# Expert products of a hybrid S5/RWKV-7 step on one core: from seven column groups of 512 to two halves of four 448-column chunks

**Trace summary.** One profiled execution on the slowest core, in us unless ns is written; L12 is line 12 of the kernel. 1 busy time (PEld: TensorE's weight loads), 2 busy tenths in 40 slices (PEclk: granted clock), 3 DMA queues, 4 the chain that ended last, 5 costly groups with the idle time before them and its releaser, 6 DMA issues.

```text
span 2138.6 us, 79758 instructions
## 1 busy us (share of the span) xinstructions
PE 1919.6 (90%) x37566; PEld 1625.6 (76%) x37566; DVE 541.2 (25%) x1076; ACT 348.6 (16%) x632; POOL 44.9 (2%) x58
## 2 busy tenths in 40 slices
PE   8999988999999999879888888988889888889887
PEld 6877967999977789668767767677777677677775
DVE  7384454455344745420000000000000000000011
ACT  2233212434212142111010010000100100100001
POOL 0000000000000000000000000000000000000000
PEclk9999999999999999979999999999999999999999
DMA  8421034445333300527888988978888888889883
GB/s 325 127 82 61 3 120 189 150 166 178 138 118 101 109 34 3 203 104 286 308 322 299 336 310 303 336 285 306 309 302 334 292 304 317 313 325 345 338 305 121
DMA packets 70356, 476.17 MB, mean 223 GB/s; under 512 B 8976, under 2 KB 11184, under 8 KB 14808
## 3 DMA queue, kind: packets, MB, share of 16 engines
q1 hardware_dynamic: 65312, 451.27, 56.8%
q0 software_dynamic: 4416, 18.65, 2.8%
q10 hardware_dynamic: 304, 1.08, 0.1%
HBM read 462.87 MB, written 10.25 MB: 221 GB/s over the span
## 4 chain that ended last, share of the span: by engine, by line
PE 47%; issue 7%; DVE 0%; DMA 0%; ACT 0%; DVEq 0%
PE bank L456 46%; PE bank L1269 1%; PE bank L1177 0%; PE bank L1188 0%; DMA arena<-tokens_dram,token_i 0%; DVE arena L1714 0%; DVE x L2329 0%; DVE rstd L1712 0%; ACT arena L1317 0%; ACT rstd L1317 0%; DVEq L141 0%; DVE arena L2385 0%
## 5 line engine op out<-in xcount | busy, mean ns | idle before, releaser
L456 PE MATMUL bank<-ring,arena 128*32 128x128 f32 (+2 forms) x27040 | 980.0, 302 | 151.2 <-issue 150.0
L456 PEld LDWEIGHTS bank<-ring,arena 128*32 128x32 f32 (+1 forms) x27040 | 811.0, 113 | 297.2 <-issue 201.7
L456 PE MATMUL bank<-arena,ring 128*128 128x280 f32 (+2 forms) x1856 | 432.7, 395 | 18.7 <-DVE arena L1941 7.8
L456 PEld LDWEIGHTS bank<-arena,ring 128*128 128x128 f32 (+1 forms) x1856 | 339.8, 192 | 97.8 <-issue 22.1
L1317 ACT ACTIVATE arena<-bank 128x384 f32<-128x384 f32 (+11 forms) x367 | 155.7, 454 | 1403.4 <-PE bank L456 1272.1
L2338 DVE TENSOR_TENSOR arena<-arena,bank 128x384 f32<-128x384 f32 x56 | 31.0, 554 | 1013.0 <-PE bank L456 1013.0
L456 PE MATMUL bank<-arena 64*64 64x64 f32 (+17 forms) x4688 | 161.2, 235 | 12.3 <-ACT arena L1317 5.4
L456 PEld LDWEIGHTS bank<-arena 64*64 64x64 f32 (+8 forms) x4688 | 137.3, 132 | 35.4 <-issue 23.1
L456 PE MATMUL bank<-h_hi,fw_hi 128*128 128x280 f32 x352 | 104.1, 296 | 5.1 <-DVE h_lo L2214 5.1
L456 PE MATMUL bank<-h_lo,fw_hi 128*128 128x280 f32 x352 | 103.6, 294 | 0.0
L456 PE MATMUL bank<-h_hi,w_lo 128*128 128x280 f32 x352 | 103.4, 294 | 0.0
(11 more groups left out here) (248 smaller groups left out, 941.1 us busy)
## 6 DMA issues: line engine op xcount, KB each, us to landing
ring<-wstream_dram SPq DMA_DIRECT2D x427, 1024.0 KB, 5.6
parts_dram<-zeros_dram POOLq DMA_DIRECT2D x1, 2112.0 KB, 14.0
s<-s_dram POOLq DMA_DIRECT2D x2, 1024.0 KB, 13.8
o_rw_dram<-s POOLq DMA_DIRECT2D x2, 1024.0 KB, 12.5
arena<-parts_dram POOLq DMA_DIRECT2D x2, 1024.0 KB, 11.0
x<-x_dram SPq DMA_DIRECT2D x2, 560.0 KB, 4.7
y_dram<-arena SPq DMA_DIRECT2D x4, 264.0 KB, 2.2
arena<-s_b_dram POOLq DMA_DIRECT2D x2, 512.0 KB, 6.5
```

Of the source, the lines that this page charges most:

```text
L456: return nc.tensor.matmul(out, lhsT, rhs, start=start, stop=stop, **k)
```

**Starting point.**

- time, median of 3 runs: 2148.05 us (2143.42 to 2160.5)
- the profiled execution's own time: 2140.49 us
- its span: 2138.6 us
- PE busy (matmul): 1919.6 us, 90%, 37566 records
- PEld busy (weight load): 1625.6 us, 76%
- DVE, ACT, POOL busy: 541.2, 348.6, 44.9 us
- DMA over the span: 476.17 MB, mean 223 GB/s

**Computes.**

```python
def swiglu(h, w1, w3, w2):
    return (jax.nn.silu(h @ w1) * (h @ w3)) @ w2

def moe_ffn(h, w_router, w1, w3, w2):          # h: 280 tokens x 1024; w1, w3: 8 x 1024 x 3584; w2: 8 x 3584 x 1024
    logits = (h @ w_router).astype(jnp.float32)
    top_v, top_i = lax.top_k(logits, TOP_K)    # 2 of 8 experts
    gates = jax.nn.softmax(top_v, axis=-1)
    combine = jnp.sum(jax.nn.one_hot(top_i, N_EXPERTS, dtype=jnp.float32) * gates[..., None], axis=-2)
    ...
    for e in range(N_EXPERTS):
        out = out + combine[..., e:e + 1] * swiglu(h, w1[e], w3[e], w2[e])
    return out

# trunk, per layer l of 2 (float32 throughout)
h = rmsnorm(x, norm_mix[l]); proj = h @ w_in[l]
ya = s5_branch(...); yb = rwkv7_branch(...)
x = x + (sigmoid(g_a) * ya + sigmoid(g_b) * yb) @ w_out[l]
h2 = rmsnorm(x, norm_ffn[l])
x = x + (swiglu(h2, ...) if l % 2 == 0 else moe_ffn(h2, ...))
y = rmsnorm(x, norm_final)
```

**Patch.** The experts' weights get a stream of their own, in slots of 128 x 1792 (0.92 MB), 48 per expert, through the same memory as a ring of eight. The 3584 features are taken as two halves. In a half, w1 fills banks 0 to 2 (one for each group of 32 tokens) and w3 banks 3 to 5, each product streaming 448 columns into a quarter of a bank's partitions: 384 such products per expert. The w2 products stay 336 of 256 columns, all behind both halves. SiLU, multiplication and the transposes come per half and per group of tokens, in six pieces of 448 columns and the 21 transposes of 128 columns in two batches. The banks of gathering, selecting and combining are moved accordingly, and so are the places in the order of products at which these run.

```diff
-FW = 512
-NG = DE // FW
 CAP = 96
 GT = 32
 NJ = CAP // GT
-WC = FW // 4
+NQ = P // GT
+SG = 2
+WC = DE // SG // NQ
+NB = DE // NQ // P
+SB = (3, 4)
+DQ = D // NQ
...
+ESLOT = NQ * WC
+ERING = RING * SLOT // ESLOT
+S_UP, S_DOWN = 2 * SG * DC, DE * D // P // ESLOT
+S_EXPERT = S_UP + S_DOWN
...
+def up_slot(s, kind, q):
+    return (2 * s + kind) * DC + q
+
+
+def down_at(c, q):
+    b = NQ * c + q
+    n = ESLOT // DQ
+    return S_UP + b // n, b % n * DQ
+
+
+LIST = up_slot(0, 1, 4)
+TURN_0 = up_slot(1, 0, 2)
+TURN_1, TURN_SEL, TURN_GATHERED = 6, 8, 12
+COMBINE = {16 + i: (2 * i, 2 * i + 1) for i in range(4)}
...
-        act_e, sil_e = ar(23872, NJ * P), ar(24256, NJ * P)
-        at = ar(24640, 2, NJ, P)
+        act_e, sil_e = ar(0, NJ, SG * WC), ar(2688, NJ, WC)
+        at = ar(4032, NB, NJ, P)
...
+            for s in range(ERING):
+                sp.wait_ge(S["weights_used"], S_DENSE - RING + ((s + 1) * ESLOT - 1) // SLOT + 1)
+                sp.dma_start(eslot(s), a["estream"][s]).then_inc(eslot_in[s], 16)
+            with sp.Fori(1, E * S_EXPERT // ERING) as r:
+                for s in range(ERING):
+                    sp.wait_ge(S["weights_used"], r * ERING + (S_DENSE + s - ERING + 1))
+                    sp.dma_start(eslot(s), a["estream"][bass.ds(r * ERING + s, 1)].rearrange("o p n -> (o p) n"))\
+                        .then_inc(eslot_in[s], 16)
...
+            def expert_arrived(i, n):
+                pe.wait_ge(eslot_in[n % ERING], (i * (S_EXPERT // ERING) + (n // ERING + 1)) * 16 + eslot_from[n % ERING])
+
+            def up_products(i, s, kind, q):
+
+                n = up_slot(s, kind, q)
+                expert_arrived(i, n)
+                w = eslot(n).rearrange("p (k m) -> p k m", k=NQ)
+                for j in range(NJ):
+                    for k in range(NQ):
+                        last = mm(pools[NJ * kind + j][quarter(k), 0:WC], he[:, q, quarter(j)], w[:, k, :], q == 0, q == DC - 1)
+                last.then_inc(S["weights_used"], 1)
+
+            def turn_act(i, s):
+
+                pe.wait_ge(S["eup_act"], i * (SG * NJ) + (s + 1) * NJ)
+                b0 = SB[0] * s
+                for j in range(NJ):
+                    for b in range(SB[s]):
+                        last = nc.tensor.transpose(pools[NJ * (1 - s) + j][:, b * P:(b + 1) * P], act_e[:, j, (b0 + b) * P:(b0 + b + 1) * P],
+                                                   ident[:])
+                    last.then_inc(S["et_ps"], 1)
+
+            def down_products(i, c):
+
+                b, part = c // NQ, c % NQ
+                if c == 0:
+                    pe.wait_ge(S["y_row_out"], i + 1)
+                if c == NQ * SB[0]:
+                    pe.wait_ge(S["et_out"], i * (SG * NJ) + SG * NJ)
+                for q in (0, NQ - 1):
+                    if down_at(c, q)[1] == 0 or q and down_at(c, q)[1] < q * DQ:
+                        expert_arrived(i, down_at(c, q)[0])
+                for t in range(NJ):
+                    for q in range(NQ):
+                        n, at_ = down_at(c, q)
+                        last = mm(pools[6 + t // 2][quarter(q), t % 2 * DQ:t % 2 * DQ + DQ], at[:, b, t, quarter(part)],
+                                  eslot(n)[:, at_:at_ + DQ], c == 0 and t != 1, c == NB * NQ - 1, skip_group_check=True)
+                if any(down_at(c, q)[1] + DQ == ESLOT for q in range(NQ)):
+                    last.then_inc(S["weights_used"], 1)
+
             def expert(i, last_of=None):
 
-                for n, (kind, g, part) in enumerate(ORDER):
-                    pe.wait_ge(slot_in[n % RING], (i * (S_EXPERT // RING) + (S_DENSE // RING + n // RING + 1)) * 16)
-                    if n == 0:
-                        pe.wait_ge(S["he_out"], i * 2 + 2)
-                    if kind == "w1" and part == 0:
-
-                        pe.wait_ge(S["eup_silu"], i * NG + (g + 1))
-                    if kind == "w3" and part == 0:
-
-                        pe.wait_ge(S["eup_act"], i * NG + (g + 1))
-                    if kind != "w2":
-                        w = slot(n).rearrange("p (k m) -> p k m", k=4)
-                        for c in range(4):
-                            q = 4 * part + c
-                            for j in range(NJ):
-                                for k in range(4):
-                                    last = mm(pools[0 if kind == "w1" else 1][quarter(k), j * WC:(j + 1) * WC], he[:, q, quarter(j)],
-                                              w[:, c, k * WC:(k + 1) * WC], q == 0 and j == 0, q == DC - 1, skip_group_check=True)
-                    else:
-                        if part == 0:
-                            pe.wait_ge(S["et_out"], i * NG + (g + 1))
-                            if g == 0:
-                                pe.wait_ge(S["y_row_out"], i + 1)
-                        w = slot(n).rearrange("p (j m) -> p j m", j=2)
-                        for j in range(2):
-                            b = 2 * part + j
-                            for t in range(NJ):
-                                for k in range(4):
-                                    last = mm(pools[4 + t // 2][quarter(k), t % 2 * 256:t % 2 * 256 + 256], at[:, g % 2, t, quarter(b)],
-                                              w[:, j, k * 256:(k + 1) * 256], g == 0 and b == 0 and t != 1, g == NG - 1 and b == 3,
-                                              skip_group_check=True)
-                    last.then_inc(S["weights_used"], 1)
-                    if n in TURN:
-                        gt = TURN[n]
-                        pe.wait_ge(S["eup_act"], i * NG + (gt + 2))
-                        if gt:
-                            pe.wait_ge(S["et_out"], i * NG + gt)
-                        for t in range(NJ):
-                            last = nc.tensor.transpose(pools[2][:, t * P:(t + 1) * P], act_e[:, t * P:(t + 1) * P], ident[:])
-                        last.then_inc(S["et_ps"], 1)
+                pe.wait_ge(S["he_out"], i * 2 + 2)
+                for s in range(SG):
+                    for kind in range(2):
+                        if s:
+                            if kind == 0:
+                                pe.wait_ge(S["eup_silu"], i * (SG * NJ) + NJ)
+                            else:
+                                pe.wait_ge(S["et_out"], i * (SG * NJ) + NJ)
+                        for q in range(DC):
+                            up_products(i, s, kind, q)
+                            n = up_slot(s, kind, q)
+                            if n == LIST and last_of is None:
+                                list_slots(i + 1)
+                            if n == TURN_0:
+                                turn_act(i, 0)
+                for c in range(NB * NQ):
+                    down_products(i, c)
+                    if c == TURN_1:
+                        turn_act(i, 1)
                     if last_of is None:
-                        if n == LIST:
-                            list_slots(i + 1)
-                        if n == TURN_GATHERED:
+                        if c == TURN_GATHERED:
                             turn_gathered(i + 1)
...
-            def silu_out(i, g):
-                used(i, SLOT_OF["w1", g, 1] + 1)
-                ac.wait_ge(S["eup_act"], i * NG + (g + 1))
-                fn(sil_e, pools[0][:, 0:NJ * WC], ACT.Silu).then_inc(S["eup_silu"], 1)
-
-            def turned_out(i, g):
-                ac.wait_ge(S["et_ps"], i * NG + (g + 1))
-                fn(at[:, g % 2], pools[2][:, 0:NJ * P].rearrange("p (t b) -> p t b", t=NJ), ACT.Identity).then_inc(S["et_out"], 1)
+            def silu_out(i, s):
+                used(i, up_slot(s, 0, DC - 1) + 1)
+                ac.wait_ge(S["eup_act"], i * (SG * NJ) + s * NJ)
+                for j in range(NJ):
+                    fn(sil_e[:, j], pools[j][:, 0:WC], ACT.Silu).then_inc(S["eup_silu"], 1)
+
+            def turned_out(i, s):
+                for j in range(NJ):
+                    ac.wait_ge(S["et_ps"], i * (SG * NJ) + (s * NJ + j + 1))
+                    src = pools[NJ * (1 - s) + j][:, 0:SB[s] * P].rearrange("p (b t) -> p b t", b=SB[s])
+                    fn(at[:, SB[0] * s:SB[0] * s + SB[s], j], src, ACT.Identity).then_inc(S["et_out"], 1)
 
             def expert(i, last_of=None):
                 row_out(i, "y_row_out")
                 weight_out(i)
                 silu_out(i, 0)
-                for g in range(1, NG):
-                    silu_out(i, g)
-                    turned_out(i, g - 1)
-                    if g == 3 and last_of is not None:
-                        sel_out(last_of)
+                turned_out(i, 0)
+                silu_out(i, 1)
+                turned_out(i, 1)
...
-            def act_out(i, g):
-                dve.wait_ge(S["eup_silu"], i * NG + (g + 2))
-                dve.wait_ge(S["weights_used"], i * S_EXPERT + (S_DENSE + SLOT_OF["w3", g, 1] + 1))
```

(139 more changed lines are left out.)

**Effect.** The kernel after takes 1935.54 us (median of 4 runs, 1929.73 to 1937.6), the kernel before 2147.47 us (median of 4).

What follows compares the result with a forecast made beforehand. The prediction took TensorE as the limit before and the weights' stream after: 126 us per expert, 998 us for eight against 1136, saving about 136 us. It forecast 2012 us, range 1982 to 2055.

Steps and rivals of the forecast that it cites:

- the stream's ceiling: In the experts' weight stream: at most 360 GB/s, so an expert's 45.5 MB take 126 us and become the limit.
- TensorE's sum: In the experts after the change: about 74 us for 384 products, 37 for w2, some 5 for transposes and lists, about 116.
- the gaps go with the number of instructions: TensorE's waits without a releaser in the experts, 113.4 us over 840, about 19 per expert, were expected mostly gone.
- 142: Time of one expert in the kernel before, in us, read from the timeline; eight take about 1136 us.
- The windows ... extrapolate to 370 to 380 GB/s at a full share; I allow 360: Weight stream: from 303 GB/s at share 0.82 and 334 at 0.88, with the allowance for a slot's shorter rows.
- the 126 us that capped the saving at 136 us: Weight-stream time per expert for 45.5 MB at 360 GB/s, limiting the saving TensorE alone would give, 180 us and more.
- 126 x 8 - 20 + 10 against 1136: Eight experts' stream, less 20 us for the ring's starting content, plus 10 for ramp and tail: 998 us, against 1136 before.
- SyncE's wait for used slots: In the experts before, SyncE's queue waited 689.8 of 840 us for used slots, taken to show TensorE sets the pace.
- cost of shorter rows: In the new slots' stream: 360 GB/s allowed against 370 to 380; in the slower case shorter rows add 2%.

**Why the prediction was wrong: the stream's ceiling, not TensorE's sum.**

- **The main cause of the 212 us: TensorE no longer stands for late instructions.** Before, 1680 products per expert used up a block of 128 matmul records and 128 weight loads in 3.7 us, and TensorE stood 0.2 to 2.8 us between blocks and up to 5.2 us in front of an expert, 113.4 us in 840. Each of these 73 gaps ends 1.2 to 1.9 us after a 16 KB packet of the instruction queue landed. Per expert TensorE stood about 19.5 us before and about 3 after (15.3 us in 660), so eight experts make about 130 of the 212 us. With the weights' stream cut to an eighth and every product kept, the kernel before took 1974.78 us in place of 2147.47 to 2154.83, so 173 to 180 us hung on the load of the DMA; the kernel after lost only 17 us to it. With the products of after cut into four again, in the slots and the order of after, the time went to 2225.15 us. So the number of products did it, not the order or the slots. The forecast said that the gaps go with the number of instructions; that held.
- **A part of those 173 to 180 us is the granted clock.** The seven windows of before, 1100 to 2080 us, had a mean of 0.967; with the weights' stream cut to an eighth it had 0.99 to 1.00. The low level is half speed, so 3.3% of an expert's 145 us, some 5 of the 22 us that the stream costs an expert, is an upper estimate for it. It wasn't tried apart from the gaps.
- **A smaller part is what the kernels differ by without the stream's load.** With an eighth of the stream in both, the kernel after is 57 us faster than the kernel before. Counted alike, from start to start, records of 128 columns came every 28.0 ns there, and those of 448 columns every 94.0 (29.34 us for 312); at two records to a product that is 56.0 and 53.7 ns per 128 columns, some 3 us per expert, or 25 of the 57. A few gaps of 0.3 us more stayed beside the light stream; the rest is not taken apart. That 57 and 173 less 17 make the 212 is no proof of these shares: the sum holds by the way they are formed.
- **TensorE's sum was nearly right, partly by luck.** The forecast had 116 us per expert; with TensorE's loop over the experts written out, it took 113.3 us from one list of slots to the next with no idle time, and with the loop's jump, for which the sum had no term, 119. TensorE alone, by the forecast's own numbers, saves 8 x (142 - 116) = 208 us, which is 1940 us. But an expert before took 144 to 150 us, not 142, and this slip and the missing jump offset each other.
- **The step that failed: "The windows ... extrapolate to 370 to 380 GB/s at a full share; I allow 360".** I divided the rate by the DMA engines' busy share as if the share were a linear gauge. With only a third of TensorE's products kept, so that TensorE waits for weights, the stream of the kernel after ran at 423 GB/s, that of the kernel before, with 8 KB rows, at 420. At 423 the expert's 45.5 MB need 108 us, below TensorE's 116: the weights do not take over, and the 126 us that capped the saving at 136 us fall away; an expert took 119. With the stream cut to an eighth the kernel after gained only 17 us more, which shows it from the other side. (The forecast's terms, 126 x 8 - 20 + 10 against 1136, give 138 us and not 136; nothing hangs on it.)
- **A sign that was misread.** The forecast took SyncE's wait for used slots as the sign that TensorE sets the pace. SyncE's queue waited 82% of the time before and 74% after, but also 71% and 78% in the two kernels with a third of the products, where the stream was the limit. What tells the cases apart is TensorE's own wait for slots: 125.1 and 104.8 us of 360 in those two, none before and none after. For the kernel before the conclusion was right all the same.
- **A smaller miss.** No cost of shorter rows was found: 0.92 MB slots in 7 KB rows streamed as fast as 1 MB in 8 KB rows.

The Trainium skill, DMA: Bandwidth & Descriptors, section Where 436 GB/s comes from, gives 435 GB/s as the ceiling of the SBUF ports, 368 as a cost model's derate and about 358 per core as the limit of the HBM, which it says binds between HBM and SBUF. The 423 GB/s of one core here lie just under the first and above the others, so here the measurement decides.

**What to carry to other kernels.**

Count instructions per microsecond, not only columns: where gaps without a releaser stand every 128 matmul records, longer products or fewer of them give the time back, and the load of the DMA makes such gaps longer. Don't extrapolate a stream's ceiling from a busy share below one, nor read it from the wait of the queue that issues the stream; starve the consumer and measure it. Try to write out a hardware loop whose body is long: here, with 720 products in the body, the jump back cost 3.5 to 5.0 us, and 36 us in all.

**What the runs showed of the hardware that I had not expected.**

- Four products of 112 columns in a row on one column tile ran at half the pace of products that go round the four tiles: 53.8 ns a record against 25.5, 2643.56 us against 2225.15 in all. With two of 224 columns in a row nothing was lost: 32.50 us for 624 records against 32.52.
- The DMA engines' busy share overstates: at a share of 0.85 the stream moved 313 GB/s, at 1.02 it moved 423, where a straight line through the first gives 376.
- Instructions came late even with the weights' stream cut to an eighth: with 112-column pieces a block of 128 matmul records came every 3.8 us where TensorE needed 3.27. The Trainium skill, Runtime: NRT & Kernel Launch, section Instruction fetch mechanics, says that fetching is hidden behind the issue of instructions; here it is not. It also says that a taken branch, where its target is not in the current window, waits for a fetch of that target, and that agrees with the 3.5 to 5.0 us at the jump back.
- A short loop body was not fetched again: with a third of the products, some 1200 records of TensorE per expert, no packet of the instruction queue (q8) moved in 510 us; with some 2500 records 40 packets moved in 360 us.
- TensorE starved of weights is granted less: 0.73 to 0.81 in the windows of the two kernels with a third of the products, where it waited for slots, against 1.00 with the loop written out, where it never stood.
